# The eight sample tokens' output product, second norm and queries move from the first half of the tokens to the second

**Trace summary.** How to read it: one execution, slowest core, us unless ns; L and a number is a source line. 1 busy time by engine, 2 the same in 40 slices (tenths; PEclk the granted TensorE clock), 3 DMA queues, 4 the chain that set the end, 5 groups by cost and what they waited for, 6 DMA issues and landing times.

```text
span 2352.2 us, 24053 instructions
## 1 busy us (share of the span) xinstructions
PE 2000.5 (85%) x7730; PEld 1243.3 (53%) x7730; DVE 1626.3 (69%) x3637; ACT 727.7 (31%) x1768; POOL 672.8 (29%) x628
## 2 busy tenths in 40 slices
PE   7988999999998799989899898497777777777776
PEld 5555565789976566655445776274222233233231
DVE  4566543576553999987856898887667677576764
ACT  4333221364422534432434210213222222122222
POOL 0222133000002322233322343234443434334341
PEclk9899999999999899999999899799999989899999
DMA  6233522545568999999999999999999999999996
GB/s 251 87 139 131 181 115 107 181 149 162 175 222 334 369 326 346 344 379 415 399 357 353 377 416 416 407 398 418 419 420 420 420 419 420 376 400 416 419 402 278
DMA packets 152784, 750.34 MB, mean 319 GB/s; under 512 B 21226, under 2 KB 47402, under 8 KB 83923
## 3 DMA queue, kind: packets, MB, share of 16 engines
q0 software_dynamic: 74880, 545.29, 57.8%
q1 hardware_dynamic: 77778, 203.53, 23.9%
HBM read 717.62 MB, written 31.07 MB: 318 GB/s over the span
## 4 chain that ended last, share of the span: by engine, by line
PE 31%; DMA 25%; DVE 18%; issue 5%; ACT 3%; POOL 0%; DVEq 0%; ACTq 0%; POOLq 0%; SPq 0%
DMA t_rows<-in_experts,t_idx 21%; PE bank L2908 9%; PE bank L2564 7%; DVE t_rows L2507 6%; PE bank L2606 3%; DVE t_fin L2526 3%; DMA wring<-in_w_merge 2%; PE bank L2566 2%; PE bank L2567 2%; PE bank L2568 2%; DVE t_mixed L2309 1%; ACT t_diag L2219 1%; DMA wring<-in_w_out 1%; PE bank L2893 1%; PE bank L2575 1%
## 5 line engine op out<-in xcount | busy, mean ns | idle before, releaser
L1970 POOL DMA_INDIRECT t_rows<-in_experts,t_idx x520 | 584.1, 1123 | 1322.7 <-PE bank L2908 731.4
L2908 PE MATMUL bank<-t_rows,t_diag 128*128 128x512 f32 (+1 forms) x1528 | 748.0, 637 | 211.6 <-ACT t_diag L2219 211.4
L2507 DVE CUSTOM_DVE_ANT_0 t_rows<-t_rows,t_hn_cur 128x1024 f32<-128x1024 f32 x520 | 632.1, 1220 | 223.1 <-DMA t_rows<-in_experts,t_idx 221.1
L2908 PEld LDWEIGHTS bank<-t_rows,t_diag 128*128 128x128 f32 (+1 forms) x1528 | 291.3, 199 | 635.5 <-issue 329.2
L2219 ACT ACTIVATE t_diag<-ident,t_gg 128x128 f32<-128x128 f32 x374 | 131.1, 395 | 430.3 <-DVE t_gg L2514 426.6
L2564 PE MATMUL bank<-t_xs,wring 128*128 128x256 f32 x1024 | 238.2, 391 | 9.5 <-ACT t_last L2004 5.1
L2564 PEld LDWEIGHTS bank<-t_xs,wring 128*128 128x128 f32 x1024 | 199.5, 197 | 49.8 <-issue 19.1
L2526 DVE SCALAR_TENSOR_TENSOR t_fin<-t_rows,t_gg,t_fin 128x1024 f32<-128x1024 f32 x138 | 177.2, 1284 | 10.7
L2206 ACT ACTIVATE t_gel<-t_hid 128x2 f32<-128x2 f32 x260 | 53.0, 204 | 418.8 <-DVE t_hid L2507 417.8
L2294 DVE TENSOR_TENSOR whl<-wring,whl 128x1024 fp32r<-128x1024 f32 x51 | 62.0, 1224 | 59.4 <-ACT whl L1983 59.3
L404 PE MATMUL bank<-xnT,ring 128*128 128x280 f32 x368 | 90.5, 405 | 0.0
(11 more groups left out here) (464 smaller groups left out, 2994.8 us busy)
## 6 DMA issues: line engine op xcount, KB each, us to landing
wring<-in_w_merge SPq DMA_DIRECT2D x80, 512.0 KB, 7.5
wring<-in_w_z SPq DMA_DIRECT2D x32, 512.0 KB, 6.8
wring<-in_w_query SPq DMA_DIRECT2D x32, 512.0 KB, 9.0
ring<-in_w_ssd SPq DMA_DIRECT2D x4, 3072.0 KB, 12.3
wring<-in_w_ssd SPq DMA_DIRECT2D x24, 512.0 KB, 8.7
t_rows<-in_experts,t_idx POOLq DMA_INDIRECT x520, 14.6
s_sst<-in_state_ssd SPq DMA_DIRECT2D x4, 2048.0 KB, 8.2
o_sssd<-s_sst SPq DMA_DIRECT2D x16, 512.0 KB, 2.6
```

The costliest lines, as they stand in the source:

```text
L1970: nc.gpsimd.indirect_dma_start(rows[:, n % RING, :], None, k.dram["experts"], bass.IndirectOffsetOnAxis(idx[:, u, s:s + 1], 0)).then_inc(r ...
L2507: nc.vector.tensor_tensor_reduce(out=v, in0=v, in1=hn_cur[:, r % 2, :], scale=1.0, scalar=0.0, op0=ALU.mult, op1=ALU.add, accum_out=hid[:, ...
L2908: last = nc.tensor.matmul(ps[bank][0:round_rows(r), :], diag[:, d % DIAGS, 0:round_rows(r)], rows[:, n % RING, D + half * 512:D + half * 5 ...
```

**Old kernel.**

| | before |
|---|---|
| median of three runs | 2350.61 us |
| span of the profiled execution | 2352.2 us |
| TensorE busy / VectorE busy | 2000.5 us (85%) / 1626.3 us (69%) |
| ScalarE busy / GpSimd busy | 727.7 us (31%) / 672.8 us (29%) |
| mean HBM traffic | 318 GB/s |
| expert gathers | 520, 545.29 MB |

**Reference program.**

```python
x = x + (gate_ssd * y_ssd + gate_gla * y_gla) @ w_out          # output product ("ou", "oc")
hn = rmsnorm(x, norm2_w).reshape(b * l, D_MODEL)               # second norm ("hsq" to "hn")
x = x + peer(hn, peer_w_q, peer_sub_keys, peer_u, peer_v)
# peer, for blocks of tokens:
qh = (xb @ w_q).reshape(PEER_BLOCK, PEER_HEADS, 2, PEER_DQ // 2)   # queries ("qu")
scores = jnp.einsum('thcd,chkd->thck', qh, sub_keys)               # scores ("sco", "sc")
sv, si = lax.top_k(scores, PEER_TOPK)
...
best, pos = lax.top_k(cand, PEER_TOPK)
idx = jnp.take_along_axis(cidx, pos, axis=-1)
gate = jax.nn.softmax(best, axis=-1).astype(xb.dtype)
hid = jax.nn.gelu(jnp.einsum('thkd,td->thk', expert_u[idx], xb), approximate=False)
return jnp.einsum('thk,thkd->td', gate * hid, expert_v[idx])
```

**Change tried.** Part c = 2 is no longer worked with half 0 but with half 1. The merged columns of the samples are kept in a small tile `mixs`; the output product of half 1 multiplies them as a third part in float32. The queries of half 0 are 256 columns wide, those of half 1 264; the samples' scores, their copy and their small store move from half 0's heads to half 1's. In the output product's second half of half 0, the samples no longer have a pass of their own behind those of tiles 0 and 1. `ou` is counted with 5.2 instead of 3.5 in the pacing of half 1. GpSimd's list of gathers stays in the same order.

```diff
+def query_width(p):
+    return 2 * P if p == 0 else HCOLS
+
 def parts_of(p):
-    return 3 if p == 0 else 2
+    return 2 if p == 0 else 3
...
+    put(0, "mixkeep")
...
     for c in range(parts_of(p)):
-        if c < 2:
+        if c == 0:
             put(7.2, "oc", c)
         else:
             for u in range(4):
                 use("ou", p, 1, u)
...
-    put(2, "ht", p, 2)
-    put(0, "hs", p, 2)
+    put(2, "ht", p, 1)
+    put(0, "hs", p, 1)
...
-    strand(step([("mo", 1, KD - 1)], 0, ("w2load", 1), ("x1load", 1, 0), ("x1load", 1, 1)))
-    strand(*[step([("mix", 1, KD - 1), ("mix", 1, KD - 1)], 3.5, ("ou", 1, i, u)) for i in range(2) for u in range(4)])
+    strand(step([("mo", 1, KD - 1)], 0, ("w2load", 1), *[("x1load", 1, c) for c in range(3)]))
+    strand(*[step([("mix", 1, KD - 1), ("mix", 1, KD - 1)], 5.2, ("ou", 1, i, u)) for i in range(2) for u in range(4)])
...
-    for c in range(2):
+    for c in range(3):
...
-        step([("hs", 1, 0), ("hs", 1, 1), ("qc", 1, h - 2) if h >= 2 else None], 3.6, ("qu", 1, h, 0)), step([], 3.6, ("qu", 1, h, 1)))])
+        step([("hs", 1, 0), ("hs", 1, 1), ("hs", 1, 2), ("qc", 1, h - 2) if h >= 2 else None], 3.6, ("qu", 1, h, 0)), step([], 3.6, ("qu", 1, h, 1)))])
...
-                elif kind == "sc" and at[0] == 0:
+                elif kind == "sc" and at[0] == 1:
...
-                    act.wait_ge(kept[2], 32)
...
+                elif kind == "mixkeep":
+                    dve.wait_ge(mix_done, N[("mix", 0, KD - 1)])
+                    nc.vector.tensor_copy(mixs[:, :, :], mixT[:, :, 2 * P:HCOLS]).then_inc(mix_kept, 1)
...
-                    return nc.tensor.matmul(out, mixT[:, kt, part_cols(c)], wring[:, n % WR, cols], start=first, stop=final)
+                    x = mixT[:, kt, part_cols(c)] if c < 2 else mixs[:, kt, :]
+                    return nc.tensor.matmul(out, x, wring[:, n % WR, cols], start=first, stop=final)
...
-                    for c in range(2 if (p, i) == (0, 1) else 0, parts_of(p)):
+                    for c in range(1 if (p, i) == (0, 1) else 0, parts_of(p)):
...
-                            last = products(2 + 2 * (h % 2) + s, n, w, hnT(p), 4 * u + kk, width(p), u == 0 and kk == 0, u == 1 and kk == 3)
+                            last = products(2 + 2 * (h % 2) + s, n, w, hnT(p), 4 * u + kk, query_width(p), u == 0 and kk == 0, u == 1 and kk == 3)
```

More of the change, by code:

```diff
@@ L1357, in second_half @@
     strand(*[step([("sig", 1, j), ("mo", 1, j)], 0, ("mix", 1, j)) for j in range(KD)])
-    strand(step([("mo", 1, KD - 1)], 0, ("w2load", 1), ("x1load", 1, 0), ("x1load", 1, 1)))
-    strand(*[step([("mix", 1, KD - 1), ("mix", 1, KD - 1)], 3.5, ("ou", 1, i, u)) for i in range(2) for u in range(4)])
-    strand(*[step([("ou", 1, i, 3), ("x1load", 1, 1)], 0, ("x1", 1, i, 0), ("x1", 1, i, 1)) for i in range(2)])
-    for c in range(2):
-        strand(step([("x1", 1, 1, 1)], 0, ("hsq", 1, c)),
+    strand(step([("mo", 1, KD - 1)], 0, ("w2load", 1), *[("x1load", 1, c) for c in range(3)]))
+    strand(*[step([("mix", 1, KD - 1), ("mix", 1, KD - 1)], 5.2, ("ou", 1, i, u)) for i in range(2) for u in range(4)])
+    strand(*[step([("ou", 1, i, 3), ("x1load", 1, 2)], 0, *[("x1", 1, i, c) for c in range(3)]) for i in range(2)])
+    for c in range(3):
+        strand(step([("x1", 1, 1, 2)], 0, ("hsq", 1, c)),
                step([("hsq", 1, c)], 0, ("hms", 1, c)),
@@ L1365, in second_half @@
                step([("hrt", 1, c)], 0, ("hn", 1, c), ("keep", 1, c)),
-               step([("hn", 1, c), ("x1", 1, 1, 1)], 2., ("ht", 1, c)),
+               step([("hn", 1, c), ("x1", 1, 1, 2), ("hs", 1, 0) if c == 2 else None], 2., ("ht", 1, c)),
                step([("ht", 1, c)], 0, ("hs", 1, c)))
     strand(*[x for h in range(EH) for x in (
-        step([("hs", 1, 0), ("hs", 1, 1), ("qc", 1, h - 2) if h >= 2 else None], 3.6, ("qu", 1, h, 0)), step([], 3.6, ("qu", 1, h, 1)))])
+        step([("hs", 1, 0), ("hs", 1, 1), ("hs", 1, 2), ("qc", 1, h - 2) if h >= 2 else None], 3.6, ("qu", 1, h, 0)), step([], 3.6, ("qu", 1, h, 1)))])
     strand(*[step([("sco", 1, h - 2)] if h >= 2 else [("hn", 1, 1)], 0, ("kload", 1, h)) for h in range(EH)])
@@ L1564, in kept_by @@
         tile_kind, c = ROUNDS[r]
-        return ("keep", c // 2, c % 2) if tile_kind == "t" else ("keep", 0, 2)
+        return ("keep", c // 2, c % 2) if tile_kind == "t" else ("keep", 1, 2)
     until(("sc", 0, 0))
@@ L1573, in tail_order @@
             tile_kind, c = ROUNDS[r]
-            until(("sc", 0, EH - 1) if tile_kind == "s" else ("sc", c // 2, h))
+            until(("sc", 1, EH - 1) if tile_kind == "s" else ("sc", c // 2, h))
         if kind == "front":
@@ L1659, in stage_tail @@
         rest = sb("rest", [P, 2, NKEYS])
+        mixs = sb("mixs", [P, KD, NSAMP])
         junk = sb("junk", [P, 4 * TOPK * TOPK])
@@ L1732, in stage_tail @@
             sem, ("silu_done", "tr_done", "mul_done", "sq_done", "ss_done", "ms_done", "root_done", "scale_done"))
+        mix_kept = sem("mix_kept")
         oc_done, y_hi, y_lo, m_hi, m_lo = map(sem, ("oc_done", "y_hi", "y_lo", "m_hi", "m_lo"))
@@ L1904, in _ @@
                     sp.dma_start(kb[:, n % 2, :, :], k.dram["keys"][:, 2 * h:2 * h + 2, :]).then_inc(k_here[n % 2], 16)
-                elif kind == "sc" and at[0] == 0:
+                elif kind == "sc" and at[0] == 1:
                     h = at[1]
-                    sp.wait_ge(sc_done, N[("sc", 0, h)])
+                    sp.wait_ge(sc_done, N[("sc", 1, h)])
                     sp.dma_start(ssc[h * NSAMP:(h + 1) * NSAMP, :], ssc_head[:, :]).then_inc(ssc_here, 16)
@@ L2180, in _ @@
                     for s in range(2):
-                        last = nc.scalar.copy(q[:, s, 0:width(p)], ps[2 + 2 * (h % 2) + s][:, 0:width(p)])
+                        last = nc.scalar.copy(q[:, s, 0:query_width(p)], ps[2 + 2 * (h % 2) + s][:, 0:query_width(p)])
                     last.then_inc(qc_done, 1)
@@ L2187, in _ @@
                         act.wait_ge(choice_done, first_unit[1] + h + 1)
-                        last = nc.scalar.copy(sc[:, h, :, :].rearrange("p c n -> p (c n)"), ps[SC][:, :])
+                        nc.scalar.copy(sc[:, h, :, :].rearrange("p c n -> p (c n)"), ps[SC][:, :])
+                        if h >= 1:
+                            act.wait_ge(ssc_here, 16 * h)
+                        last = nc.scalar.copy(ssc_head[:, :], ps[SSC][0:NSAMP, 0:2 * NKEYS])
                     else:
                         if h == 0:
-                            act.wait_ge(hn_done, N[("hn", 0, 2)])
+                            act.wait_ge(hn_done, N[("hn", 0, 1)])
                         for c in range(2):
[L2193 to L2196, removed]
+                            last = nc.scalar.activation(sc[:, h, c, :], ps[SC][:, c * 256:(c + 1) * 256], ACT.Copy, scale=ss2[:, c:c + 1])
                     last.then_inc(sc_done, 1)
@@ L2463, in _ @@
                     nc.vector.tensor_tensor(mixT[:, j, 0:width(p)], mixT[:, j, 0:width(p)], term[:, 0:width(p)], ALU.add).then_inc(mix_done, 1)
+                elif kind == "mixkeep":
+                    dve.wait_ge(mix_done, N[("mix", 0, KD - 1)])
+                    nc.vector.tensor_copy(mixs[:, :, :], mixT[:, :, 2 * P:HCOLS]).then_inc(mix_kept, 1)
                 elif kind == "x1":
                     p, i, c = at
-                    if (p, i) == (0, 1) and c < 2:
-                        dve.wait_ge(oc_done, c + 1)
+                    if (p, i, c) == (0, 1, 0):
+                        dve.wait_ge(oc_done, 1)
                     else:
                         dve.wait_ge(unit_used, number[("ou", p, i, 3)] + 1)
-                    dve.wait_ge(x1_here, 16 * (3 * p + parts_of(p)))
+                    dve.wait_ge(x1_here, 16 * (2 * p + parts_of(p)))
                     v = x1_of(c)[:, i * 512:(i + 1) * 512]
@@ L2615, in _ @@
                         pe.wait_ge(qc_done, EH)
-                        for c in range(3):
+                        for c in range(2):
                             pe.wait_ge(kept[c], 32)
@@ L2842, in _ @@
                         pe.wait_ge(mix_done, N[("mix", p, KD - 1)])
-                    for c in range(2 if (p, i) == (0, 1) else 0, parts_of(p)):
-                        if c == 2 and i == 0 and u == 0:
-                            pe.wait_ge(mix_done, N[("mix", p, KD - 1)])
+                        if i == 0 and u == 0:
+                            pe.wait_ge(mix_kept, 1)
+                    for c in range(1 if (p, i) == (0, 1) else 0, parts_of(p)):
                         for kk in range(2):
@@ L2874, in _ @@
                         if h == 0:
-                            pe.wait_ge(hs_done, N[("hs", p, parts_of(p) - 1)])
+                            pe.wait_ge(hs_done, max(N[("hs", p, c)] for c in range(parts_of(p))))
                         if h >= 2:
```

**Outcome.** The kernel needs nearly the same time, 0.36% more.

The kernel became slower: 2364.45 us, median of 20 runs (2357.75 to 2368.99), where the kernel before took 2354.91 us on the same chips (20 runs, 2344.1 to 2364.09). The ratio is 1.0036, 95% interval 1.0025 to 1.0047. The forecast was faster, 2341 us.

A forecast was written before the change was run, and what follows sets the result against it. Half 0's output product was taken as bound by TensorE, half 1's as falling where the DMA engines are full. 18 us gained less 10 charged left 8 to 10 us: 2341 us, range 2318 to 2360.

The forecast's parts named there:

- the added product: Half 1's output product: sixteen float32 products of 512 columns, 32 recorded matmuls at 0.43 us, add 13.7 us.
- The heads of half 0: Half 0, eight heads: queries shrink from 7.32 to about 6.91 us, scores lose a third of 1.43 us; 3.3 and 3.8 us.
- the 8 to 10 us of the sum: Whole kernel: 18 us gained in half 0 less 10 us charged in half 1, some 8 to 10 us gained.
- the first gather starts 12 us sooner: End of half 0's output product: the gathers cannot start before it ends; the first starts about 12 us sooner.
- the sentence on the mixers' stretch: Mixers' stretch, TensorE 96%, DMA 0.94: paced a little denser, more work counted; included in the half charged, about 10 us.
- what half 0 gives back: Half 0: 10.8 us of samples' output product removed, 3.3 and 3.8 us off queries and scores; ends about 18 us sooner.
- The charge for the added work: Half 1: added product, scores and queries charged by half, about 10 us, since TensorE has slack where DMA limits.
- The strongest way to the other side: Gathers wait for weighted sums behind longer product and denser pacing; 21 us paid, 12 back: about 2360 us; slower 0.20.

**Why the prediction was wrong.**

**The main cause** of the slowdown is the pacing, not the moved work. The change counts an output-product unit of half 1 as 5.2 instead of 3.5, and this emits half 1 about two slots earlier against the expert mixer's slots from its first units on. That one number put into the kernel before, with no work moved, made it slower by 0.49% (2368.65 us against 2357.94, interval 0.34 to 0.64%). The moved work with the old number made the kernel faster by 0.20% in one set of runs and by 0.12% in another (2352.68 against 2356.56 us, 2354.60 against 2357.94). Together that is 0.29 to 0.37%, and the change measured 0.36%. Put the other way, with the work moved the new number costs 0.48 to 0.56%. Of the two small gains one has an interval that includes none (0.9966 to 1.0011 of the time before). The moved work does cost time: with the new number kept and the added product cut to an eighth, the kernel took 2356.64 us where the one before took 2356.56. But what it costs it gives back in half 0.

**What was right.** The heads of half 0 cost 6.91 us for the queries and 0.89 us for the scores, where 6.91 and 0.95 were reckoned, and the added product, taken as 13.7 us, is 14.5 us. The moved work alone is a gain, or at worst no loss: 3 to 4 us (2357.94 less 2354.60, 2356.56 less 2352.68) and not the 8 to 10 us of the sum. The forecast that the first gather starts 12 us sooner looks better than it was: it started 10.5 us sooner, but 5.0 of these were chance, there before any removed work.

**The step that failed** is the sentence on the mixers' stretch, that it is "paced a little denser, because the pacing counts more work up to the same place; that is in the half". It was given no time of its own. It costs 11 us alone (2368.65 less 2357.94), all of it in the mixers' stretch by the trace. The row of the mixers that the prediction leaned on shows TensorE at 96% and VectorE at 94% (112.63 of 120 us), and it was read for TensorE and the DMA engines alone. The number was thought of as an amount of work; what it does is to shift all of half 1 against the slots. This changes what meets on VectorE, and which engine makes which sums (by the program's list 50 of the 520 change the engine, and VectorE makes 142 instead of 138). With the number alone changed, over the same 120 MB of transfers from 786 us on, VectorE worked as long as before (304 and 302 us) and stood 9.5 us longer, for TensorE above all; the stretch was 11.7 us longer. With the work moved and the old number it stood as long as before.

**A second step came out smaller: what half 0 gives back.** It was put at 18 us, on the ground that half 0's output product "is bound by TensorE". That held before, where TensorE had no stop in it (34.4 us). With the samples' matmuls gone it doesn't: TensorE then stands 2.0 to 3.7 us for the last weights in every one of the six executions with the work moved, and in none of the two without. The 10.8 us of removed matmuls shortened the product by 5.2 us in the changed kernel and by 7.1 to 8.1 us in the other five. From the product's start to the last scores of half 0 it is 9.9 and 12.2 to 13.0 us, not 18; to the first gather 5.4 and 7.3 to 8.3 us, not 12.

**The charge for the added work** was near in size and wrong in its reason. It was "where DMA is the limit TensorE has slack, so I charge it by half", about 10 us of 21. With the moved work and the old pacing, the profiled execution that ran last lost 6.9 us against the kernel before at the output product and 3.8 us at the queries, 10.7 us together. Some slack was there: the block of the product grew by 8.0 us for 14.5 us added (38.6 to 46.6 us in the changed kernel), since TensorE had stood 6.0 us in it for weights. But it isn't TensorE's slack that sets what is lost. VectorE takes its instructions in order, and its x1 additions wait for TensorE: two stops, 6.9 and 5.3 us, in the first execution with the old pacing, two of 8.2 us with the new, one of 6.2 us before the change. In that stretch VectorE makes the weighted sums that free the gathers' buffers, so the DMA engines, at 1.01 before, ran at 0.72 from 1500 to 1520 us in the changed kernel, which lost 10.6 us there and 4.4 us at the queries, 15 us instead of 10. With the additions emitted four places later and all work done, the stops were gone, and the loss at the output product was 2.0 instead of 10.6 us, though the time fell less clearly (1.0010 of the kernel before, interval 0.9992 to 1.0027, against 1.0036); with the samples' product cut to an eighth it was 0.7 us. A return of 12 to 13 us from half 0 less a loss of 11 to 12 us in half 1 (11.8 us in the first execution) leaves about what was measured for the moved work; the 8 to 10 us of the sum came from the 18.

**What the prediction didn't have** is the samples' small score store. Moved to half 1, it goes out while the DMA engines are full, and ScalarE waited 26.4 us for it in five waits; with a tile of its own for each head the waits went, and some 4 us of the profiled execution with them (the times, 1.0023 and 1.0036 of the kernel before, overlap in their intervals).

**The strongest way to the other side** was near in time, 2360 us, and it named the weighted sums and the denser pacing. But it saw the pacing as part of the 21 us of added work, and put the loss down to sums that queue behind the longer product. In the output product's stretch it was VectorE, which makes them, that stood; and the pacing, at no added work, was enough for the whole loss.

**What stays open.** Which of the reorderings in the mixers' stretch costs the time wasn't tried: the gate chain's place, the sums that change the engine, or the shift itself; that VectorE's waits are the link is read from the traces. In the changed kernel itself the traces place only a part of the 11 to 13 us that the new number costs with the work moved: against the executions with the old number it loses 4 us more in the mixers' stretch and 3.5 us more at the output product, and gets 3 to 5 us back in between. Open too is a fall of 7.5 to 8 us near 1120 us, where nothing was added, in both executions with the work moved and the old number. A weight load that lands 4.6 to 6.6 us after TensorE was ready stands there in both and may be a cause or a companion; the other five executions fall there by 4.3 to 5.1 us, also with nothing moved, and all are measured against one execution of the kernel before, so a part may be that one's.

**What to carry to other kernels.**

A cost that a scheduler only counts is part of a change like any other: with work from two phases interleaved on in-order engines, a small constant shifts the phases against each other, here by two slots, and that number alone was worth 0.5%. Price it, or run it alone. When work is taken off an engine that is busy all through a stretch, ask what it waits for next: here it was the weights, and 10.8 us of removed matmuls gave 5 to 8 us. "The DMA engines are full" is no slack for the engines that free the buffers: look for every instruction on such an engine that waits for the one you load, and either emit it later or charge the wait in full. When two executions differ by less than half a per cent, compare them at equal bytes moved; the losses then stand out as steps at a place. Profile both kernels more than once, since here single executions of one kernel lay 3.5 us apart before any difference could act.

**What the runs showed of the hardware that was not expected.**

The store of one head's samples' scores, 8 KB, took about 10 us to land while the gathers ran; it stands in the chain of waits of the changed kernel:

```profile
1565.28 10.60 DMA t_ssc<-t_ssc_head
1576.29 10.69 DMA t_ssc<-t_ssc_head
1587.40 10.11 DMA t_ssc<-t_ssc_head
```

The Trainium skill, "DMA: Bandwidth & Descriptors", section "Issuing engines are not separate DMA queues", says that DMAs started by different engines run on the same 16 DMA engines and interleave; the trace fits this, in that a store issued by SyncE takes 10 us beside gathers issued by GpSimd at a DMA share of 1.02 (1560 to 1600 us); what such a store takes without them no run here shows.

A product of 512 columns with an eight-row output takes TensorE as long as one with 128 rows: four records in 1.88 us, eight in 3.70 us, and a float32 product is two records, 0.91 us. A single fp32r pass of the same width stands 0.23 us behind the one ahead of it in half 0:

```profile
635.06 0.40 PE L2587 MATMUL bank<-whl,xhl 128*128 128x512 f32 x1
635.29 0.39 PE L2588 MATMUL bank<-whl,xhl 128*128 128x512 f32 x1
```

The Trainium skill, "FP8 and Floating Point Precision", section "TensorE Precision Notes", gives true FP32 as four passes; the trace agrees, 0.91 being four times 0.23.
